# Two sums for the experts' scatter, one for even and one for odd experts, in a mixture-of-experts encoder

### What does this kernel compute?

```
def moe_ffn(x, ...):                       # T = 512, D = 1024, 64 experts of width 256
    scores = sigmoid(xt @ router_w)
    ...                                    # group-limited top 8 of 64, weights scaled to sum 2.5
    hb = silu(xb @ w_gate[e]) * (xb @ w_up[e])
    yb = (hb @ w_down[e]) * rw             # for the tokens that chose expert e
    routed = segment_sum(yb, row_tok)      # every token's 8 expert outputs summed
    shared = (silu(xt @ sh_gate) * (xt @ sh_up)) @ sh_down
    return routed + shared

for i in range(2):
    mix = ...
    x = layer_norm(ALPHA * x + mix, ...)
    ffn = moe_ffn(x, ...)
    x = layer_norm(ALPHA * x + ffn, ...)
```

### Which lines change?

There are two sums for each layer in DRAM, `acc[l][0]` for even experts and `acc[l][1]` for odd ones (the overflow's rows go to the odd one). The scatter's wait for the landing of the scatter before it is gone; the wait for the scatter two before it, of the same sum, stays. As soon as the even experts' scatters have landed, ScalarE's queue loads the even sum, and VectorE adds its tiles (`add_even`) between and behind the additions of the shared expert. The odd sum is loaded into a slot of the weight ring and added where the one sum was added before. Two of layer 1's weight loads move ahead of the third, which waits for that slot. The zeroing of the sums at the start is 18 transfers and not 10.

```diff
-        acc = [nc.dram_tensor(f"sum{l}", [T + NB, D], F32).ap() for l in range(DEPTH)]
+        acc = [[nc.dram_tensor(f"sum{l}_{b}", [T + NB * b, D], F32).ap() for b in range(2)] for l in range(DEPTH)]
...
+        def odd_sum(l, tt):
+            return rings(IT_EXP[l] + E - 3, tt * D, (tt + 1) * D)
...
+            sp.wait_ge(even_sum, NT * (l + 1))
...
             sp.wait_ge(acc_in[NT - 1], 16)
-            for n in range(1, 4):
-                load_owin(n)
+            load_owin(2)
+            load_owin(3)
+            sp.wait_ge(acc_sum, NT)
+            load_owin(1)
...
                 half_out(E - 1, 1, False, 1)
+
+                act.wait_ge(scattered[0], 16 * (l + 1) * E // 2)
+                for tt in range(NT):
+                    act.dma_start(xperm[:, tt, :], acc[l][0][tt * P:(tt + 1) * P, :]).then_inc(tile_in[tt], 16)
                 overflow_act(act, l)
 
                 act.wait_ge(acc_ready, l + 1)
                 for tt in range(NT):
-                    act.dma_start(xperm[:, tt, :], acc[l][tt * P:(tt + 1) * P, :]).then_inc(acc_in[tt], 16)
+                    act.dma_start(odd_sum(l, tt), acc[l][1][tt * P:(tt + 1) * P, :]).then_inc(acc_in[tt], 16)
 
             norm_and_turn(0)
...
                     dve.wait_ge(acc_in[tt], 16 * (l + 1))
-                    nc.vector.tensor_tensor(xres[:, tt, :], xres[:, tt, :], xperm[:, tt, :], ALU.add).then_inc(acc_sum, 1)
+                    dve.wait_ge(even_sum, l * NT + tt + 1)
+                    nc.vector.tensor_tensor(xres[:, tt, :], xres[:, tt, :], odd_sum(l, tt), ALU.add).then_inc(acc_sum, 1)
                     dve.wait_ge(acc_sum, l * NT + tt + 1)
                 return tile
...
                 half_out(E - 1, 1, False, 0)
-                for n in range(2 * NT):
+                def add_even(tt):
+
+                    dve.wait_ge(tile_in[tt], 16 * (l + 2))
+                    dve.wait_ge(sh_y, l * 2 * NT + 2 * tt + 2)
+                    nc.vector.tensor_tensor(xres[:, tt, :], xres[:, tt, :], xperm[:, tt, :], ALU.add).then_inc(even_sum, 1)
+
+                for n in range(4):
                     add_shared(n)
+                add_even(0)
+                add_shared(4)
+                add_shared(5)
+                add_even(1)
+                add_shared(6)
+                add_even(2)
+                add_shared(7)
+                add_even(3)
                 overflow_dve(dve, step, l)
-                dve.wait_ge(sh_y, 2 * NT * (l + 1))
-
-            norm(0, 0, lambda tt: dve.wait_ge(x_in[tt], 16))
+                dve.wait_ge(even_sum, NT * (l + 1))
+
+            norm(0, 0, lambda tt: dve.wait_ge(tile_in[tt], 16))
             dve.wait_ge(const_in, 16)
...
                     pool.wait_ge(y_act, n + (base + 1))
-                    if not (first and u == 0):
-                        pool.wait_ge(scattered[1 - b], (n - u) * 8 + (16 * ((u + 1) // 2) + 16 * (l * E // 2)))
                     pool.sem_inc(pool_tick, 1)
                     pool.indirect_dma_start(
-                        out=acc[l], out_offset=bass.IndirectOffsetOnAxis(ap=idx_cur[0:NB, u:u + 1], axis=0),
+                        out=acc[l][b], out_offset=bass.IndirectOffsetOnAxis(ap=idx_cur[0:NB, u:u + 1], axis=0),
                         in_=ysb[0:NB, b, :], in_offset=None, bounds_check=T - 1, oob_is_err=False,
                         compute_op=ALU.add).then_inc(scattered[b], 16)
...
             for l in range(DEPTH):
-                for lo in range(0, T + NB, P):
-                    hi = min(lo + P, T + NB)
-                    pool.dma_start(acc[l][lo:hi, :].rearrange("p (a c) -> p a c", a=8),
-                                   zeros[0:hi - lo, :].unsqueeze(1).to_broadcast([hi - lo, 8, P])).then_inc(acc_out, 16)
+                for b in range(2):
+                    for lo in range(0, T + NB * b, P):
+                        hi = min(lo + P, T + NB * b)
+                        pool.dma_start(acc[l][b][lo:hi, :].rearrange("p (a c) -> p a c", a=8),
+                                       zeros[0:hi - lo, :].unsqueeze(1).to_broadcast([hi - lo, 8, P])).then_inc(acc_out, 16)
```

More of the change, by code:

```diff
@@ L231, in expert @@
                     w[:, 4096:6144].rearrange("p (c d) -> p c d", c=FC))
-        x_in, const_in, bconst_in = [sem(f"x_in{tt}") for tt in range(NT)], sem("const_in"), sem("bconst_in")
+        def odd_sum(l, tt):
+            return rings(IT_EXP[l] + E - 3, tt * D, (tt + 1) * D)
+        tile_in, const_in, bconst_in = [sem(f"tile_in{tt}") for tt in range(NT)], sem("const_in"), sem("bconst_in")
         slot_full = [sem(f"slot_full{s}") for s in range(SLOTS)]
@@ L272, in build @@
         acc_ready, acc_in, acc_sum = sem("acc_ready"), [sem(f"acc_in{tt}") for tt in range(NT)], sem("acc_sum")
+        even_sum = sem("even_sum")
         SH_BANKS = (6, 2, 3, 7)
@@ L437, in body @@
                 pool.sem_inc(pool_tick, 1)
-                pool.indirect_dma_start(out=acc[l], out_offset=bass.IndirectOffsetOnAxis(ap=of_idx[0:NB, :], axis=0),
+                pool.indirect_dma_start(out=acc[l][1], out_offset=bass.IndirectOffsetOnAxis(ap=of_idx[0:NB, :], axis=0),
                                         in_=ysb[0:NB, 0, :], in_offset=None, bounds_check=T + NB - 1, oob_is_err=True,
@@ L454, in load_x @@
             def load_x(tt):
-                sp.dma_start(xres[:, tt, :], t["x"][0, tt * P:(tt + 1) * P, :]).then_inc(x_in[tt], 16)
+                sp.dma_start(xres[:, tt, :], t["x"][0, tt * P:(tt + 1) * P, :]).then_inc(tile_in[tt], 16)
             def load_win(it):
@@ L1051, in load_router @@
                 act.dma_start(rb_w, t["router_b"][l].partition_broadcast(P)).then_inc(router_in, 16)
-            act.wait_ge(acc_out, 16 * DEPTH * (NT + 1))
+            act.wait_ge(acc_out, 16 * DEPTH * (2 * NT + 1))
             load_router(0)
@@ L1600, in _ @@
             for l in range(DEPTH):
-                for lo in range(0, T + NB, P):
-                    hi = min(lo + P, T + NB)
-                    pool.dma_start(acc[l][lo:hi, :].rearrange("p (a c) -> p a c", a=8),
-                                   zeros[0:hi - lo, :].unsqueeze(1).to_broadcast([hi - lo, 8, P])).then_inc(acc_out, 16)
+                for b in range(2):
[3 more added lines that the diff above has]
+                                       zeros[0:hi - lo, :].unsqueeze(1).to_broadcast([hi - lo, 8, P])).then_inc(acc_out, 16)
             pool.dma_start(bconsts[:], t["bconsts"]).then_inc(bconst_in, 16)
             pool.dma_start(tok_all[:], t["tok_all"]).then_inc(bconst_in, 16)
-            pool.wait_ge(acc_out, 16 * DEPTH * (NT + 1))
+            pool.wait_ge(acc_out, 16 * DEPTH * (2 * NT + 1))
             moe(0)
```

### What does the profiler show before the change?

How to read it: one execution, slowest core, us unless ns; L and a number is a source line. 1 busy time by engine, 2 the same in 40 slices (tenths; PEclk the granted TensorE clock), 3 DMA queues, 4 the chain that set the end, 5 groups by cost and what they waited for, 6 DMA issues and landing times.

```text
span 1773.8 us, 47940 instructions
## 1 busy us (share of the span) xinstructions
PE 1700.6 (96%) x19932; PEld 1154.6 (65%) x19933; DVE 635.9 (36%) x1294; ACT 243.6 (14%) x457; POOL 654.7 (37%) x794
## 2 busy tenths in 40 slices
PE   6999999999999999999979999999999999999994
PEld 4576467777776777777634456676777777777771
DVE  4645363332322233332264054523333233233226
ACT  0046110101110011011013012011011011011010
POOL 0200025455545555545200000545545555555440
PEclk9999999999999999999989999999999999999997
DMA  7450049999999999999572125599999999999963
GB/s 304 117 173 1 36 187 368 386 391 387 389 392 383 364 387 387 387 392 387 155 256 95 48 107 202 220 393 390 391 386 391 375 389 388 391 387 387 390 228 105
DMA packets 106725, 527.38 MB, mean 297 GB/s; under 512 B 20720, under 2 KB 23416, under 8 KB 56736
## 3 DMA queue, kind: packets, MB, share of 16 engines
q1 hardware_dynamic: 65808, 435.58, 60.4%
q0 software_dynamic: 35488, 76.62, 16.9%
q10 hardware_dynamic: 5360, 14.20, 2.2%
HBM read 498.25 MB, written 61.60 MB: 316 GB/s over the span
## 4 chain that ended last, share of the span: by engine, by line
PE 89%; DMA 5%; DVE 4%; issue 1%; ACTq 0%; POOL 0%; ACT 0%; DVEq 0%; POOLq 0%; SPq 0%
PE ps L560 87%; DMA sum<-work 3%; DMA xperm<-tokens,work 2%; PE ps L836 1%; PE ps L575 1%; DVE xres L1143 1%; DMA lnp<-in_ln_in_b 0%; DVE work L1247 0%; DVE work L1132 0%; DVE xres L1179 0%; DVE xres L1146 0%; DVE work L1338 0%; POOL xperm L1554 0%; PE ps L802 0%; DVE work L1330 0%
## 5 line engine op out<-in xcount | busy, mean ns | idle before, releaser
L560 PEld LDWEIGHTS ps<-work,ring 128*64 128x64 f32 x16384 | 684.0, 139 | 88.1 <-issue 84.2
L560 PE MATMUL ps<-work,ring 128*64 128x96 f32 x16384 | 708.0, 247 | 2.3 <-DVE work L1347 1.2
L560 PE MATMUL ps<-ring,work 128*96 128x512 f32 (+1 forms) x1152 | 525.1, 601 | 0.2 <-issue 0.2
L1554 POOL DMA_INDIRECT xperm<-tokens,work x384 | 395.0, 1029 | 188.6 <-POOL work L1549 106.7
L560 PEld LDWEIGHTS ps<-ring,work 128*96 128x96 f32 (+1 forms) x1152 | 180.7, 166 | 249.9 <-issue 234.5
L1575 POOL DMA_INDIRECT sum<-work x128 | 189.7, 1482 | 415.3 <-DMA sum<-work 254.4
L1347 DVE TENSOR_TENSOR work<-work,ps 128x192 f32<-128x192 f32 x128 | 45.3, 354 | 591.3 <-PE ps L560 435.7
L989 ACT ACTIVATE work<-ps,work 96x512 f32<-96x512 f32 x128 | 87.5, 684 | 767.0 <-PE ps L560 760.2
L1330 DVE STREAM_TRANSPOSE work<-xperm 128x768 f32<-128x768 f32 x128 | 124.7, 975 | 122.1 <-DMA xperm<-tokens,work 121.6
L560 PE MATMUL ps<-ring,xT 128*128 128x512 f32 (+1 forms) x384 | 154.4, 561 | 0.0
L1538 POOL DMA_DIRECT2D tokens<-xperm x8 | 4.4, 552 | 380.8 <-ACT xperm L951 380.8
(11 more groups left out here) (132 smaller groups left out, 680.9 us busy)
## 6 DMA issues: line engine op xcount, KB each, us to landing
ring<-in_exp_w_gate SPq DMA_DIRECT2D x128, 1024.0 KB
ring<-in_exp_w_up SPq DMA_DIRECT2D x128, 1024.0 KB
ring<-in_exp_w_down SPq DMA_DIRECT2D x128, 1024.0 KB, 13.2
xperm<-tokens,work POOLq DMA_INDIRECT x384
ring<-in_o_w_in SPq DMA_DIRECT2D x8, 768.0 KB
sum<-work POOLq DMA_DIRECT2D x8, 512.0 KB, 9.7
tokens<-xperm POOLq DMA_DIRECT2D x8, 512.0 KB, 2.9
xperm<-sum ACTq DMA_DIRECT2D x8, 512.0 KB, 6.2
```

The costliest lines, as they stand in the source:

```text
L560: return nc.tensor.matmul(o, lhsT, rhs, start=first, stop=last)
L1554: pool.indirect_dma_start(out=xg[:, u, k, :], out_offset=None, in_=xs[l].rearrange("t (a c) -> (t a) c", a=4), in_offset=bass.IndirectOffs ...
```

### What were the times without the change?

| | |
|---|---|
| time, median of 3 (lowest to highest) | 1775.67 us (1775.62 to 1776.62) |
| the profiled execution's own time | 1775.76 us |
| its span in the profile | 1773.8 us |
| TensorE busy | 1700.6 us (96%) |
| VectorE, ScalarE, GpSimd busy | 635.9 us, 243.6 us, 654.7 us |
| mean granted TensorE clock | 0.986 of full speed |
| bytes moved by DMA | 527.38 MB, mean 297 GB/s |

### What did the forecast say?

TensorE, with gaps, was taken to bound the experts. Waits (9 us) and slower clock (3 us) gave 12 us less, the ends 2 us more: 1775.7 - 10 = 1765.7 us, range 1760.5 to 1771.5.

### What happened to the run time?

The edit saved 0.87% of the run time.

The changed kernel took 1760.15 us, median of three runs (1759.77 to 1761.42), against 1775.67 us before. The ratio is 0.9913, with a 95% interval of 0.989 to 0.9935. The span of the profiled execution is 1758.4 us against 1773.8 us.

The account below looks back on a forecast made before the run.

Parts of the forecast that it names:

- A scatter that waits for the landing of the one before it delays the gathers behind it, and these leave TensorE without its table: In the experts: without the wait, gathers leave 4 to 5 us earlier, more than TensorE's longest wait for comparisons, 2.9 us.
- Of TensorE's 10.2 us of waits, 9 us go: In the experts: 9 of the 10.2 us TensorE stood in eight waits for VectorE's comparisons were taken as gone.
- The slower clock behind the gaps is worth 3 us, and a gap costs nothing else: Matmuls behind TensorE's eight gaps: half of one stretch's 0.8 us for each gap, 3 us less; no other gap cost counted.
- The ends cost 2 us together: Ends of both layers: the last even tile adds 1.2 us per layer, part returned in layer 0; 2 us more together.
- VectorE, not the transfer of the sum, sets the end: Layer ends: the sum's first addition started 0.43 us after the last shared one, so VectorE, not the transfer, set the end.
- Two scatters in flight might crowd the transfers so that nothing is won: Rival: gathers land as late as before, ends cost 1.2 us each, 1778 us; slower by over 0.2% had chance 0.05.

### Why the direction was right and the forecast gain too small

The prediction was a gain of 10 us, and 15.5 us were measured. Its steps one by one:

**A scatter that waits for the landing of the one before it delays the gathers behind it, and these leave TensorE without its table.** Right, and it is the main cause of the measured gain. With this wait alone put back into the changed kernel, TensorE waited 10.8 us for the comparisons again (10.2 us before, nothing in the changed kernel), the experts of the two layers took 10.4 and 8.0 us longer, and the kernel took 1783.33 us beside 1777.66 us for the kernel before. The changed kernel's ratio is 0.9913 and that run's 1.0032: in it the missing wait is worth 0.0119 of 1777.66 us, 21 us. The two separate sums gain nothing by themselves and cost 5.7 us with their new ends. They are what permits the wait to go. The Trainium skill, "DMA: Bandwidth & Descriptors", section "Rules for kernel authors", says that another accumulate's write that lands between an accumulating DMA's read and its write is lost. No run here let two scatters into one sum overlap, so none shows it.

**Of TensorE's 10.2 us of waits, 9 us go.** All of them went.

**The slower clock behind the gaps is worth 3 us, and a gap costs nothing else.** This is the step that failed, by a term that was mis-sized and by one that was put at nothing without a reason.

The mis-sized term is the clock, 4.9 us where the sum had 3. I took half of the one slow stretch that I had read, 0.8 us of matmuls, for each of eight gaps. The clock does not fall a little behind each gap: it fell behind three of the eight, and each fall cost 1.6 to 1.7 us. I had also read one fall too small, since the four matmuls ahead of that stretch took 1.44 us and not 0.81.

The term put at nothing is the restart, and it is the larger miss. From one product of gate and up to the next, ten periods with a table in them were 18.9 us longer before than after. Of this 10.2 us are waits and 4.9 us clock, and 3.8 us are left. A gap cuts the table's sixteen thin matmuls in two: at 533 us they took 1.23 us beside the wait, and after the change they take 0.84 us in a row. That is 0.4 us for each of eight gaps, about 3.2 us. The other 0.55 us lie in two periods of layer 1 that had no wait in the trace. In one of them, at 1353 us, the sixteen took 1.14 us.

So the experts' loops gained 18.9 us and not 12. They gave 2.0 us back in four periods at the end of layer 1, where TensorE now waits for weights (1.7 us by the wait row), which leaves 16.9 us (12.2 and 4.7).

**The ends cost 2 us together.** Nearly right in size, partly by luck. The end of layer 1 takes 1.0 us more, one even addition of 1.23 us less a little. In layer 0 a part came back, as expected. With the even tiles ahead of it the first addition of the odd sum started 0.9 us later after the start of the shared down projection, but in the first norm VectorE waited 0.27 us for ScalarE and not 0.99, so TensorE's first transposes of normed rows came only 0.15 us later. What released ScalarE sooner was not isolated. Two things that the forecast did not have then cancel: the sixteen matmuls behind these transposes took 9.02 us instead of 7.67, at a lower granted clock, and a dip ahead of layer 1's experts did not come, where sixteen matmuls took 7.12 us instead of 8.82. So between the layers 0.2 us are won. That pair is a matter of the clock, and no run here ties it to the change. The start is 0.7 us later, a cost that I had put at nothing. The starts of the five experiments, with the same added zeroing, lie from 0.2 us earlier to 1.1 us later than before, so the cause of the 0.7 us is open.

**VectorE, not the transfer of the sum, sets the end.** Right for the changed kernel, but only because the wait is gone. With the wait put back for experts 32 to 63 alone, VectorE stood 3.42 us for the odd sum at the end of layer 0, and the stretch between the layers and the end of layer 1 were together 8.9 us longer than in the changed kernel, though the experts kept their whole gain (1764.56 us).

**Two scatters in flight might crowd the transfers so that nothing is won.** This did not happen to the gathers. VectorE's waits for them fell from 121.6 to 17.1 us. It happened a little to the weights: a down projection's landed 22.9 us after their issue and not 13.2, and the four longer periods at the end of layer 1 go with it. With the wait alone put back the weights landed after 13.4 us again, and those periods were as short as before.

The sum that was measured in the traces is 12.2 + 4.7 + 0.2 less and 1.0 + 0.7 more: 15.4 us. Against the 10 us of the forecast, 4.9 us come from the expert stages (16.9 instead of 12) and 0.5 us from the ends and the start (1.5 instead of 2). The 4.9 us are 3.8 of the missing term, 1.9 of the clock and 1.2 of the waits, less the 2.0 us at the end of layer 1.

Two questions were open behind the result. The first was whether each wait costs its share. It does not. With the wait for experts 0 to 31 alone the kernel took 1778.48 us, the whole loss. With it for experts 32 to 63 TensorE had no gap for the comparisons. The second was whether the wait acts through the gathers alone. With the wait in place but the gathers issued one scatter earlier, the gaps at the comparisons and the dips of the clock in the experts were gone, yet TensorE stood 19.8 us for results whose buffer was not free, and the kernel took 1786.43 us beside 1779.78. Why the later half of a layer bears the wait and the earlier does not was not isolated.

### What carries over to other kernels?

When a queue waits for its own last transfer to land, look at what stands behind that wait on the same engine and which buffers it keeps: a wait that costs its own engine nothing can cost the bounding engine through either. Splitting an accumulated target in two makes such a wait unnecessary, and the second half is cheap only if it is loaded and added in idle time of the engine that ends the kernel: here that part was worth about 6 us. Count the gaps of TensorE with all that comes with them: read the granted clock behind every gap, rather than spreading one sample over all of them, and compare a whole period with a gap to one without, since the work that a gap cuts in two took 0.4 us longer here.

### What did the runs show of the hardware?

A short gap of TensorE was followed by a full dip of the granted clock or by none. In the kernel before, three of eight gaps in the experts were followed by one, after waits of 2.0, 2.9 and 1.5 us, each 1.6 to 1.7 us of missing clock, and a wait of 1.6 us was followed by none. The length of the wait did not decide. With the wait alone put back, a dip came after 1.2 us (at 534 us) and none after 2.15 us (at 341 us). One dip was twice as long. With the wait put back for experts 0 to 31 it came after a wait of 2.3 us and cost 3.4 us (8 x 0.43):

```profile
534.00:542.00 8.00, 7.39 (x88) 6.43 (x90) 1.12 (x3) 0.31 (x1) 3.08 (x5) 0.57 1.01 376
```

With the gathers ahead, 27 short waits of at most 2.0 us, 19.8 us in all, had no dip among them.

Without the scatter's wait the weights land later after their issue. Those of a down projection landed 13.2 us after their issue before, by the page of the kernel before:

```profile
ring<-in_exp_w_down SPq DMA_DIRECT2D x128, 1024.0 KB, 13.2
```

and 22.9 us after it in the page of the kernel after:

```profile
ring<-in_exp_w_down SPq DMA_DIRECT2D x128, 1024.0 KB, 22.9
```

With the wait alone put back it was 13.4 us again. Long windows in the experts show a DMA share of 1.01 and 1.02 with 381 and 387 GB/s before, and 1.01 and 1.02 with 382 and 388 GB/s after. In the last 60 us of layer 1's experts TensorE now waits 1.7 us for up weights, where it waited for none before. The Trainium skill, "DMA: Bandwidth & Descriptors", section "Issuing engines are not separate DMA queues", says that transfers of all issuing engines run on the same 16 DMA engines and interleave. The traces agree in so far as the weights of SyncE's queue landed later once GpSimd's queue was served sooner. That a further gain in the experts would need fewer bytes as well as less work on TensorE is my inference from these numbers, and no run here tests it.
